# Output projection of the prompt groups by Strassen's seven products, with weight combinations cycled through four buffers

**Trace summary.** The page is one execution under the profiler, slowest core; times in us unless marked ns, Lnnn a source line. Parts: engine busy times, 40 slices in busy tenths (PEclk is TensorE's granted clock), DMA queues, the critical chain, the costliest instruction groups (busy, mean ns, idle before and its releaser), DMA issues. The chain is left out here.

```text
span 1750.8 us, 29537 instructions
## 1 busy us (share of the span) xinstructions
PE 1682.9 (96%) x10578; PEld 1432.3 (82%) x10578; DVE 746.5 (43%) x2000; ACT 411.1 (23%) x867; POOL 582.5 (33%) x950
## 2 busy tenths in 40 slices
PE   8999999999999999998499999999999999999993
PEld 5768676767667676766399999999999999999993
DVE  3536263646455473645433233333334333433433
ACT  2413141313213141312112221212222212222121
POOL 1101111111101010111244445545555565555664
PEclk9999999999999999999599999999999999999997
DMA  9410202001010101024487889898999999999961
GB/s 290 172 73 1 97 0 80 16 36 60 36 60 24 72 12 72 1 61 111 169 267 251 274 259 306 278 304 278 290 315 318 299 318 328 323 310 313 323 214 38
DMA packets 150388, 308.53 MB, mean 176 GB/s; under 512 B 38694, under 2 KB 41671, under 8 KB 150344
## 3 DMA queue, kind: packets, MB, share of 16 engines
q1 hardware_dynamic: 117448, 253.82, 43.6%
q0 software_dynamic: 32896, 54.10, 11.0%
HBM read 284.78 MB, written 67.23 MB: 201 GB/s over the span
## 5 line engine op out<-in xcount | busy, mean ns | idle before, releaser
L359 POOL TENSOR_TENSOR pad<-mhalf 128x1 f32<-128x1 f32 x296 | 114.7, 387 | 968.1 <-ACT h2T L945 239.8
L897 PE MATMUL ps<-w_out_sb,w_in_sb 128*128 128x156 f32 (+4 forms) x3072 | 395.1, 286 | 1.3 <-ACT w_out_sb L1036 1.3
L897 PEld LDWEIGHTS ps<-w_out_sb,w_in_sb 128*128 128x128 f32 x3072 | 386.9, 190 | 1.5 <-issue 1.5
L754 PE MATMUL ps<-cols_sb,w_in_sb 128*128 128x256 f32 (+1 forms) x1728 | 360.6, 369 | 0.7 <-ACT cols_sb L952 0.7
L754 PEld LDWEIGHTS ps<-cols_sb,w_in_sb 128*128 128x128 f32 x1728 | 313.7, 191 | 43.9 <-issue 3.8
L816 PE MATMUL ps<-w_out_sb,cols_sb 128*128 128x512 f32 x544 | 237.9, 598 | 5.6 <-DVE cols_sb L1231 5.6
L816 PEld LDWEIGHTS ps<-w_out_sb,cols_sb 128*128 128x128 f32 x544 | 103.7, 192 | 133.4 <-issue 127.5
L1414 DVE TENSOR_TENSOR w_out_sb<-ps,w_out_sb 128x128 f32<-128x128 f32 (+4 forms) x128 | 39.4, 308 | 376.7 <-ACT w_out_sb L1049 376.6
L1049 ACT ACTIVATE w_out_sb<-ps 128x128 f32<-128x128 f32 (+4 forms) x128 | 37.2, 291 | 469.5 <-PE ps L897 469.5
L897 PE MATMUL ps<-w_out_sb,rows_sb 128*128 128x156 f32 (+4 forms) x1024 | 136.9, 285 | 0.0
L897 PEld LDWEIGHTS ps<-w_out_sb,rows_sb 128*128 128x128 f32 x1024 | 130.7, 189 | 0.0
(11 more groups left out here) (211 smaller groups left out, 1793.9 us busy)
## 6 DMA issues: line engine op xcount, KB each, us to landing
w_in_sb<-in_w_gate SPq DMA_DIRECT2D x32, 2048.0 KB, 9.2
w_in_sb<-in_w_up SPq DMA_DIRECT2D x16, 2048.0 KB, 21.5
w_in_sb<-in_w_down SPq DMA_DIRECT2D x16, 2048.0 KB
rows_sb<-in_w_up SPq DMA_DIRECT2D x16, 2048.0 KB, 21.0
cols_sb<-in_w_down SPq DMA_DIRECT2D x16, 2048.0 KB, 19.8
rows_sb<-in_x SPq DMA_DIRECT2D x34, 512.0 KB, 3.6
acc_rows<-rows_sb SPq DMA_DIRECT2D x17, 512.0 KB, 2.7
h_rows<-cols_sb SPq DMA_DIRECT2D x17, 512.0 KB, 2.9
```

Of the source, the lines that this page charges most:

```text
L359: return eng.tensor_tensor(pad[:, n:n + 1], mhalf[:, 0:1], mhalf[:, 0:1], ALU.mult)
L754: mm = pe.matmul(bank[:, cc * n:(cc + 1) * n], w_in_v[:, k, col:col + P], hT[:, k, 0:n], start=(k == 0), stop=(k == KD - 1))
L897: mm = pe.matmul(bank[:, m * CH:m * CH + size], w[:, k, f * P:(f + 1) * P], xTm[:, k, :, 0:size // 2], start=(k == 0), stop=(k == KD - 1))
```

**Timings so far.**

| what | value |
|---|---|
| time, median of 3 runs | 1752.17 us (1748.42 to 1752.19) |
| profiled execution: time, span | 1752.44 us, 1750.8 us |
| TensorE busy (PE) | 1682.9 us, 96% |
| VectorE busy (DVE) | 746.5 us, 43% |
| ScalarE busy (ACT) | 411.1 us, 23% |
| GpSimd busy (POOL) | 582.5 us, 33% |
| mean granted TensorE clock | 0.98 |
| DMA | 308.53 MB, mean 176 GB/s |
| output projection (line 816) | 544 passes, 237.9 us of TensorE |

**Computes.**

```python
out_a, v_rows = gmlp_spatial_gate(u_a, v_a, ...)
hseq, h_last = rglru(xc, h0, ...)
out_b = hseq.astype(x.dtype) * jax.nn.gelu(g_b)
x = x + jnp.concatenate([out_a, out_b], axis=-1) @ lp['w_out']
h2 = rms_norm(x, lp['norm2_g'])
moe = hier_moe(h2.reshape(B * T, D), ...)
x = x + moe.reshape(B, T, D)
...
y = rms_norm(x, final_norm_g)
```

**Change tried.** For a prompt group the output projection is a product of a 2x2 arrangement of blocks: two token tiles by two halves of channels (a1 and a2 in catT), times the four quarters of w_out. The four accumulations of eight steps become seven products of four steps each. VectorE makes the combinations of the operand: two sums in the fourth part of gate_sb, one difference in place in the right half of a1, one in the left half of a2. GpSimd makes combinations of the weights once, in the first group (mix), and three of them are stored in a DRAM tensor. w_out's place in SBUF is split into four buffers of 1 MB, and SyncE reloads them as products finish: six loads in each loop group, of quarters of w_out or of stored combinations. VectorE adds the seven results onto xr. The seventh product takes the PSUM bank of the first. The spatial gate result sS moves into xcT. The last group keeps the plain projection but takes it by halves of channels: the a1 half first, and VectorE makes that half of catT in the middle of the scans.

```diff
--- before.py
+++ after.py
@@ -58,9 +58,13 @@
         done = [0] * BANKS
         for name, times, jobs in segments:
             per = [0] * BANKS
-            for j, job in enumerate(jobs):
-                self.where[name, job] = (j % BANKS, per[j % BANKS])
-                per[j % BANKS] += 1
+            fresh = 0
+            for job in jobs:
+                job, _, same = job.partition("@")
+                b = self.where[name, same][0] if same else fresh % BANKS
+                fresh += not same
+                self.where[name, job] = (b, per[b])
+                per[b] += 1
             self.first[name], self.per[name] = list(done), per
             done = [d + times * p for d, p in zip(done, per)]
 
@@ -82,7 +86,7 @@
     jobs += [f"ga{c}" for c in range(NC)] + ["gg0", "gg1"] + (["pf"] if prev else [])
     jobs += [f"s{t}" for t in range(tiles)] + ["u0", "u1"]
     jobs += [f"xT{j}" for j in range(4)] if ahead else []
-    return jobs + [f"o{t}{h}" for t in range(tiles) for h in range(2)]
+    return jobs + (["p2", "p4", "p1", "p5", "p6", "p3", "p7@p2"] if tiles == GT else ["o00", "o01"])
 
 
 PAIRS = range(KD // 2)
@@ -126,6 +130,7 @@
 
 
         acc = nc.dram_tensor("acc_rows", [NTOK, DW], F32).ap()
+        mixed = nc.dram_tensor("w_mixed", [3, P, 4 * BANK], F32).ap()
         h2_rows = nc.dram_tensor("h2_rows", [NTOK, D], F32).ap()
         table = nc.dram_tensor("slot_table", [NE * SLOTS + CH, 2], U32).ap()
 
@@ -133,7 +138,8 @@
         w_in = sb("w_in_sb", [P, KD * 2048])
         w_out = sb("w_out_sb", [P, KD * D])
         w_in_v = w_in[:].rearrange("p (k n) -> p k n", k=KD)
-        w_out_v = w_out[:].rearrange("p (k n) -> p k n", k=KD)
+        w_flat = [w_out[:, s * 4 * BANK:(s + 1) * 4 * BANK] for s in range(4)]
+        w_q = [x.rearrange("p (k n) -> p k n", k=4) for x in w_flat]
         rows_m = sb("rows_sb", [P, 2, GT, D])
         xa, xr = rows_m[:, 0], rows_m[:, 1]
         h2T = sb("h2T", [P, KD, P])
@@ -145,7 +151,9 @@
         xcT = sb("xcT", [P, NC, G])
         ri = sb("ri", [P, 2, NC, G])
         gate_m = sb("gate_sb", [P, 4, NC, G])
-        aT, qT, gt, sS = (gate_m[:, i] for i in range(4))
+        aT, qT, gt = (gate_m[:, i] for i in range(3))
+        sS = xcT
+        sums = gate_m[:, 3].rearrange("p a b -> p (a b)").rearrange("p (s k n) -> p s k n", s=2, k=4)
         gS = sb("gS", [P, NC, G])
         vn = sb("vn", [P, GT, DA])
         g1b = sb("g1b", [P, D])
@@ -257,6 +265,11 @@
         g1row_loaded = sem("g1row_loaded")
         xb_loaded = sem("xb_loaded")
         const_w2 = sem("const_w2")
+        mix_ready = sem("mix_ready")
+        mix_stored = [sem(f"mix_stored{i}") for i in range(2)]
+        wo_loaded = [sem(f"wo_loaded{i}") for i in range(4)]
+        sum_ready = sem("sum_ready")
+        both_ready = sem("both_ready")
         wsTs_loaded = sem("wsTs_loaded")
         conv_loaded = sem("conv_loaded")
         const_dma = sem("const_dma")
@@ -437,7 +450,27 @@
             sp.wait_ge(zeroed, 1)
             sp.dma_start(acc.rearrange("(n p) d -> p n d", p=P)[:, :, D:],
                          none_yet.rearrange("p (n d) -> p n d", d=DW - D)).then_inc(table_ready, 16)
-            sp.dma_start(w_out_v, a["w_out"].rearrange("(k p) n -> p k n", p=P)).then_inc(const_w2, 16)
+
+            def quarter(i, j):
+                return a["w_out"].rearrange("(k p) n -> p k n", p=P)[:, 4 * i:4 * i + 4, j * BANK:(j + 1) * BANK]
+
+            def load_q(s, src):
+                sp.dma_start(w_q[s], src).then_inc(wo_loaded[s], 16)
+
+            def load_mixed(s, i):
+                sp.dma_start(w_flat[s], mixed[i]).then_inc(wo_loaded[s], 16)
+
+            for s, (i, j) in ((3, (0, 0)), (2, (0, 1)), (0, (1, 1)), (1, (1, 0))):
+                sp.dma_start(w_q[s], quarter(i, j)).then_inc(const_w2, 16)
+            sp.wait_ge(mix_ready, 2)
+            sp.dma_start(mixed[1], w_flat[2]).then_inc(mix_stored[1], 16)
+            sp.wait_ge(mix_ready, 4)
+            sp.dma_start(mixed[0], w_flat[0]).then_inc(mix_stored[0], 16)
+            sp.dma_start(mixed[2], w_flat[1]).then_inc(wo_loaded[1], 16)
+            sp.wait_ge(mix_stored[1], 16)
+            load_q(2, quarter(0, 0))
+            sp.wait_ge(mix_stored[0], 16)
+            load_q(0, quarter(1, 0))
 
             def rows(dst, g, t):
                 n = g * GT + t
@@ -449,9 +482,31 @@
                     if t == 0:
                         wait_full(sp, seg, it, "xT3")
                     load_x(g + 2, t, xa, xa_loaded)
-                for t in range(tiles):
-                    wait_out(sp, seg, it, f"o{t}1")
+                def store_x1(t, job):
+                    wait_out(sp, seg, it, job)
                     sp.dma_start(rows(acc, g, t)[:, 0:D], xr[:, t]).then_inc(acc_stored[t], 16)
+
+                if tiles == GT:
+                    wait_full(sp, seg, it, "p2")
+                    load_mixed(0, 0)
+                    wait_full(sp, seg, it, "p4")
+                    load_q(1, quarter(1, 1))
+                    wait_full(sp, seg, it, "p1")
+                    load_mixed(2, 1)
+                    if seg == "final":
+                        wait_full(sp, seg, it, "p5")
+                        load_q(3, quarter(0, 1))
+                    wait_full(sp, seg, it, "p6")
+                    load_q(0, quarter(1, 0))
+                    if seg != "final":
+                        wait_full(sp, seg, it, "p3")
+                        load_mixed(1, 2)
+                    store_x1(0, "p3")
+                    wait_full(sp, seg, it, "p7")
+                    load_q(2, quarter(0, 0))
+                    store_x1(1, "p7")
+                else:
+                    store_x1(0, "o01")
                 for t in range(tiles):
                     sp.wait_ge(h2_ready[t], g + 1)
                     sp.dma_start(rows(h2_rows, g, t), h2[:, t]).then_inc(h2_stored[t], 16)
@@ -585,6 +640,16 @@
                     pool.indirect_dma_start(table, bass.IndirectOffsetOnAxis(ap=slot[:, t, k:k + 1], axis=0),
                                             pay[:, t, k, :], None).then_inc(scattered, 16)
 
+            def mix():
+
+                pool.wait_ge(const_w2, 64)
+                nc.gpsimd.tensor_tensor(w_flat[3], w_flat[2], w_flat[3], ALU.subtract).then_inc(mix_ready, 1)
+                nc.gpsimd.tensor_tensor(w_flat[2], w_flat[0], w_flat[2], ALU.subtract).then_inc(mix_ready, 1)
+                pool.wait_ge(mix_ready, 1)
+                nc.gpsimd.tensor_tensor(w_flat[0], w_flat[0], w_flat[3], ALU.subtract).then_inc(mix_ready, 1)
+                pool.wait_ge(mix_ready, 3)
+                nc.gpsimd.tensor_tensor(w_flat[1], w_flat[1], w_flat[0], ALU.subtract).then_inc(mix_ready, 1)
+
             def group(g, tiles, prev, ahead):
                 for t in range(tiles):
                     pool.wait_ge(var_ready, g * GT + t + 1)
@@ -594,6 +659,8 @@
                     nc.gpsimd.tensor_tensor(vrs[:, t], vrs[:, t], mhalf[:], ALU.pow).then_inc(vrs_ready, 1)
                 for t in range(ahead):
                     root(t, squares(g + 1, "in", t))
+                if isinstance(g, int) and g == 0:
+                    mix()
                 for t in range(prev):
                     scatter((g - 1) * GT + t, t)
                 for t in range(tiles):
@@ -806,18 +873,54 @@
                     channels("u", 0, p)
                 if ahead:
                     inputs(seg, it, ahead, (g + 1) * GT + ahead)
-                first_use(const_w2, 16)
-                wait_out(pe, seg, it, "u1")
-                pe.wait_ge(cat_ready, g + 1)
-                for t in range(tiles):
-                    for h in range(2):
-                        bank = wait_free(pe, seg, it, f"o{t}{h}")
-                        for k in range(KD):
-                            mm = pe.matmul(bank[:, :], catT[:, k, t * P:(t + 1) * P],
-                                           w_out_v[:, k, h * BANK:(h + 1) * BANK], start=(k == 0), stop=(k == KD - 1))
-                        mm.then_inc(full(seg, f"o{t}{h}"), 1)
+                if tiles == GT:
+                    products(seg, it, g)
+                else:
+                    wait_out(pe, seg, it, "u1")
+                    for x, count in enumerate((2 * NPG + 1, 2 * NPG, 2 * NPG + 1, 1)):
+                        pe.wait_ge(wo_loaded[x], 16 * count)
+                    for i in range(2):
+                        if i:
+                            pe.wait_ge(cat_ready, g + 1)
+                        for h in range(2):
+                            bank = wait_free(pe, seg, it, f"o0{h}")
+                            for k in range(4):
+                                mm = pe.matmul(bank[:, :], catT[:, 4 * i + k, 0:P], w_q[((2, 3), (0, 1))[i][h]][:, k, :],
+                                               start=(i == 0 and k == 0), stop=(i == 1 and k == 3))
+                            if i:
+                                mm.then_inc(full(seg, f"o0{h}"), 1)
                 if ahead:
```

(95 more changed lines are left out.)

**Outcome.** Run time went down by 0.92%.

The kernel takes 1735.09 us (1733.57 to 1735.24) where it took 1751.49 us beside it: ratio 0.9908, 95% interval 0.9891 to 0.9925, so about 16 us or 0.9% faster. The profiled executions, 1733.57 and 1752.44 us, differ by 18.9 us.

The account below looks back on a forecast made before the run. The prediction took TensorE, which never pauses in the eight prompt groups, as the bound there: 1752 - 27.5 (fewer passes) - 5 (last group) + 11 (first group) = 1731 us, range 1722 to 1742.

Parts of the forecast that it names:

- Seven products instead of eight, 27.5 us won: Output projection of the eight prompt groups: 8 fewer TensorE passes of 0.43 us each, 3.45 us a group, 27.5 us in all.
- Reloads and vector work cost nothing: Prompt groups: added vector operations, near 0.7 us each, fit VectorE's waits; a reloaded 1 MB quarter has about 10 us, no stall.
- The strongest case for a slower kernel: Prompt groups: three reloads one after another, 10.75 us each, lose 15 us eight times, 1845 us; chance of slower 0.04.
- the forecast's other two terms: Some 5 us saved in the last group's projection and 11 us lost before the first group's first product.
- The last group, 5 us: Last group's projection: half of its 32 passes can start in the middle of the 4.77 us scans, saving some 5 us.
- The first group, 11 us lost: First group: combining, storing and reloading weights stalls the first product 3 to 13 us, perhaps 3 more of slow passes; 11 taken.

**Why the prediction was right in its total and wrong in one step.**

The forecast was 1731 us, from 1722 to 1742; the kernel takes 1735.09 us, where it took 1751.49 us (ratio 0.9908, interval 0.9891 to 0.9925). The main cause of the gain is the eighth of the projection that is no longer done: with seven block products in place of eight, a prompt group (two tiles of 128 tokens) runs 56 TensorE passes of 0.43 us instead of 64, 3.48 us won in each of eight groups, 27.8 us. A good half of it, 16.2 us, is lost again once, in the first group, where the first product starts at 96.58 us instead of 80.42, because GpSimd's combinations of the weights both hold up VectorE and delay the weights.

- **Seven products instead of eight, 27.5 us won: right.** TensorE had no gap in these groups before, so the passes came off the time one for one; 27.8 us measured.
- **Reloads and vector work cost nothing: right.** In the loop a reloaded quarter of 1 MB landed 5.8 to 6.3 us after its issue in the median, against the roughly 10 us that were free, and TensorE was busy 677.98 of the 679 us from 121 to 800 us. VectorE shows 73 us more over the span, some 12 us of them the blocked instructions of the first group (see below); the rest fitted into waits that it had. The strongest case for a slower kernel, reloads that run one after another at 10.75 us each, did not come. A likely reason, which no run here tests, is that the queue has little else to carry there: the DMA engines were 34% busy from 121 to 800 us. The 1845 us named for that case counts only the 27.5 us won and 120 us lost; with the forecast's other two terms it would be 1851.
- **The last group, 5 us: right.** The last group's projection now begins with the half of the operand that is ready in the middle of VectorE's scans. The two traces differ by 6.8 us there; with the old order of that group put back the kernel took 1740.95 us, and the order is worth 4 to 6 us. Part is the earlier start, part are slower passes after idle time: after 5.55 us of idle time the 32 passes took 16.7 us (granted clock 0.50 in their first 4.6 us), after 1.67 us they took 14.0 (granted clock 1.00).
- **The first group, 11 us lost: the step that failed, in size and in mechanism.** The prediction let the first product start at 83 to 93 us and counted only the chain of combining, storing and reloading. Two of its terms were too small: GpSimd's four combinations took 20.4 us (63.15 to 83.52 us; 4.5 to 5.5 us each) where 10 to 20 us were allowed, and from the store's issue to the first product it took 13 us (83.54 to 96.58 us) where 10 were allowed for store and reload. The store was priced well (4.0 us in the median, 5 allowed); the reload, issued by 87.93 us, took 8.9 us instead of 5, among another store and another reload of 1 MB. And it left out a second cause of the same size: while GpSimd combined, VectorE was held up in every instruction with two inputs in SBUF, and in a scale with one. The scale of 1024 columns took 3.93 us instead of 0.69, a product of two SBUF tiles 5.42 instead of 1.22, the four scans (the recurrence) 6.79 instead of 2.68, and each ended about its usual length behind the GpSimd instruction beside it. The next group's input rows were ready at 91.0 us instead of 78.6, 12.4 us late, and TensorE's transposes of them, which run ahead of the first product, began as late. These 12.4 us, 1.7 us by which the transposes were slower after the idle time, and 1.9 us of waiting for the weights behind them make up 16.0 of the 16.2 us.
- **Which of the two it was: both, each by itself.** With GpSimd's combinations cut from 2048 to 8 columns the first product started at 81.18 us. With four full ones added behind these, where no weight waits for them, it started at 96.37 us and the kernel took 14.7 us more than with 8 columns; with the 8-column ones begun some 17 us later, when VectorE had done its work undisturbed, it started at 96.42 us and the kernel took 17.6 us more. In the changed kernel they overlap: the transposes end at 94.7 us, and the weights hold the product up only 1.9 us longer. Mending either alone leaves nearly all of the loss: in both runs the first product is 15.2 us later than with 8 columns, in the changed kernel 15.4.

VectorE's waiting agrees with the Trainium skill, "SBUF — State Buffer", section "Who interferes with whom": VectorE and GpSimd share one pair of SBUF ports; a VectorE instruction with two SBUF inputs contends with a GpSimd instruction that reads SBUF, one in a 2-port mode with any GpSimd instruction, and the one that comes second waits for all of it. The traces agree, also in the exception: an addition with one input in PSUM kept its length beside GpSimd's third combination (1.40 us for two, 1.41 before). The scale, with one SBUF input, was held as well (3.93 us instead of 0.69); that fits the rule only if it ran in a 2-port mode, which no trace here shows. The trace has 20.4 us of such GpSimd instructions, and VectorE's part of the chain grew by 12.4 us.

Two terms missed on opposite sides: 16.2 us lost instead of 11, 6.8 us between the traces in the last group instead of 5. The measured time lies 4 us above the forecast. That it is no more is in part luck: the cause that the prediction left out, about 15 us by itself, fell on the same time as the delay of the weights and was not added to it.

**What to carry to other kernels.**

Price the once-only set-up of a cheaper algorithm with as much care as the loop that it feeds: here it gave back 16.2 of the 27.8 us, because it lay on the way to the first use. When work goes to GpSimd, look at what VectorE does in the same stretch, and allow for a wait in every VectorE instruction with two SBUF inputs; here a scale with one waited too. When two causes of the same size overlap, take away each by itself in an experiment of its own; the trace of the changed kernel shows 1.9 us of waiting for the weights, and only the run with VectorE undisturbed showed that they cost 15.2 us by themselves.

**What the runs showed of the hardware that was not expected.**

- Four VectorE scans of 256 columns took 2.68 us by themselves, 6.79 us in the changed kernel, where they ran beside GpSimd's last combination alone, and 15.22 us in the run with the last group's old order, where three combinations ran beside them (68.76 to 83.94 us). Which VectorE instruction is hit depends on when GpSimd's begins: in that run the product of 1024 columns began at 63.18 us, ahead of GpSimd's first combination at 63.83, and kept its 1.23 us.
- GpSimd lost time as well. In the changed kernel its second combination began 0.59 us before the end of VectorE's long scale, its third 1.12 us before that of the long product, and they took 4.96 and 5.53 us where the first took 4.52: longer by nearly these stretches, as if GpSimd waited in its turn.
- After idle time TensorE starts slowly: after 12.3 us without work the 16 transposes took 3.67 us instead of 1.97 (granted clock 0.50 from 91.0 to 94.7 us, the lower level of 1.2 GHz; 1.00 from 97 us on), and after 17.3 us, in the run with the narrow combinations begun late, the next 24 passes took 13.2 us instead of 10.5 (granted clock 0.53 in their first 5.6 us, 1.00 in the 5 us behind them).
